# Sums over the two heads of a tile: one full TensorE matmul in place of a pair of 64 x 64 ones

### What does this kernel compute?

```python
kk = (k * k_k).astype(f32).reshape(hs)
kk = kk / jnp.maximum(jnp.sqrt(jnp.sum(kk * kk, axis=-1, keepdims=True)), 1e-12)   # key lengths
...
mean = jnp.mean(y, axis=-1, keepdims=True)                                          # centers
var = jnp.mean(jnp.square(y - mean), axis=-1, keepdims=True)                        # spreads
y = (y - mean) * lax.rsqrt(var + GN_EPS)
...
bonus = jnp.sum(r_h * k_h * r_k.astype(f32), axis=-1, keepdims=True) * v_h          # bonus sums
```

### What does the change do?

Each pair of 64 x 64 matmuls over the two heads of a tile becomes one matmul over all 128 partitions, with the whole of `bones` or `center` as weights. Semaphores, the order of the groups, the PSUM banks and the moving data stay. `per_tile(4, half, ...)` writes the same banks, 4 to 7, that `head_lengths(half)` wrote. The key lengths come to 8 matmuls of 272 columns instead of 16; each of the 15 groups of centers, spreads and bonus sums comes to 8 matmuls of 64 columns (16 in the last chunk) instead of 16.

```diff
-            def head_lengths(half):
-
-                for i in range(4):
-                    for rows in HEAD_ROWS:
-                        last = pe.matmul(ps[rows, 4 + i, 0:L], bones[rows, rows], rkr[rows, 4 * half + i, :], start=True, stop=True)
-                last.then_inc(pre_pe, 1)
-
...
             pe.wait_ge(pre_act, 7)
-            head_lengths(0)
+            per_tile(4, 0, lambda f, k: bones[:], lambda f, k: rkr[:, f, :], L)
             piece(4, 2, 5)
             pe.wait_ge(pre_act, 8)
-            head_lengths(1)
+            per_tile(4, 1, lambda f, k: bones[:], lambda f, k: rkr[:, f, :], L)
             piece(4, 5, 8)
...
-            def over_heads(b, lhs, rhs, c, done):
+            def whole_heads(b, lhs, rhs, c, done):
 
                 n = CHUNK_LENGTHS[c]
                 for f in range(RT):
-                    for rows in HEAD_ROWS:
-                        last = pe.matmul(ps[rows, b, C * f:C * f + n], lhs[rows, rows], rhs(f)[rows], start=True, stop=True)
+                    last = pe.matmul(ps[:, b, C * f:C * f + n], lhs, rhs(f), start=True, stop=True)
                 last.then_inc(done, 1)
 
             def centers(c):
                 pe.wait_ge(y_ready, c + 1)
-                over_heads(7, center, lambda f: kn[:, f, T0[c]:T0[c] + CHUNK_LENGTHS[c]], c, centered)
+                whole_heads(7, center[:], lambda f: kn[:, f, T0[c]:T0[c] + CHUNK_LENGTHS[c]], c, centered)
 
             def spreads(c):
                 pe.wait_ge(ysq_ready, c + 1)
-                over_heads(7, bones, lambda f: ysq[c][:, f, 0:CHUNK_LENGTHS[c]], c, spread_done)
+                whole_heads(7, bones[:], lambda f: ysq[c][:, f, 0:CHUNK_LENGTHS[c]], c, spread_done)
 
             def bonus_sums(c, b):
                 pe.wait_ge(bonus_keys_ready, c + 1)
-                over_heads(b, bones, lambda f: z[:, 12 + f, 1 + T0[c]:1 + T0[c] + CHUNK_LENGTHS[c]], c, bonus_done)
+                whole_heads(b, bones[:], lambda f: z[:, 12 + f, 1 + T0[c]:1 + T0[c] + CHUNK_LENGTHS[c]], c, bonus_done)
```

### What does the profiler show before the change?

How to read it: one execution, slowest core, us unless ns; L and a number is a source line. 1 busy time by engine, 2 the same in 40 slices (tenths; PEclk the granted TensorE clock), 3 DMA queues, 4 the chain that set the end, 5 groups by cost and what they waited for, 6 DMA issues and landing times.

```text
span 2428.2 us, 54209 instructions
## 1 busy us (share of the span) xinstructions
PE 2385.4 (98%) x21898; PEld 2294.9 (95%) x21898; DVE 1522.2 (63%) x1951; ACT 1038.2 (43%) x1292; POOL 167.3 (7%) x197
## 2 busy tenths in 40 slices
PE   7999999999999999999999999999999999999996
PEld 7999999999999999999889999899999999998896
DVE  6577665665866666565444666647767667664444
ACT  5543333344544443444444456555444344344442
POOL 2000000001400000000000310015000000000001
PEclk9999999999999999999999999999999999999998
DMA  7443222345455555555555473354555555555553
GB/s 240 153 163 123 82 89 91 112 142 183 148 191 181 184 182 180 186 183 183 189 186 189 148 252 131 117 179 154 191 185 179 190 184 179 191 186 188 190 185 104
DMA packets 116224, 406.04 MB, mean 167 GB/s; under 512 B 12624, under 2 KB 19760, under 8 KB 115824
## 3 DMA queue, kind: packets, MB, share of 16 engines
q1 hardware_dynamic: 109248, 392.22, 49.4%
q10 hardware_dynamic: 6832, 11.68, 1.4%
HBM read 401.69 MB, written 2.15 MB: 166 GB/s over the span
## 4 chain that ended last, share of the span: by engine, by line
PE 93%; DVE 4%; ACT 1%; issue 1%; ACTq 0%; DVEq 0%
PE ps L1637 17%; PE ps L1638 17%; PE ps L1639 17%; PE ps L1633 11%; PE ps L1635 6%; PE ps L1797 5%; PE ps L1786 2%; PE ps L1609 2%; PE ps L1610 2%; PE ps L1611 2%; PE ps L1788 2%; PE ps L1787 2%; DVE wl L899 1%; PE ps L2000 1%; DVE h L1382 1%; PE ps L2002 1%
## 5 line engine op out<-in xcount | busy, mean ns | idle before, releaser
L899 DVE TENSOR_TENSOR wl<-raw,wh 128x1024 fp32r<-128x1024 f32 x744 | 915.5, 1239 | 761.0 <-ACT wh L525 760.4
L525 ACT ACTIVATE wh<-raw 128x1024 fp32r<-128x1024 f32 x744 | 781.0, 1057 | 1036.0 <-PE ps L1639 558.6
L1637 PE MATMUL ps<-xh,wh 128*128 128x256 f32 (+2 forms) x3456 | 979.6, 283 | 18.9 <-DVE xl L924 18.2
L1638 PE MATMUL ps<-xl,wh 128*128 128x256 f32 (+2 forms) x3456 | 976.6, 283 | 0.0
L1639 PE MATMUL ps<-xh,wl 128*128 128x256 f32 (+2 forms) x3456 | 976.3, 282 | 0.0
L1637 PEld LDWEIGHTS ps<-xh,wh 128*128 128x128 f32 x3456 | 652.9, 189 | 22.5 <-DVE wl L899 16.2
L1638 PEld LDWEIGHTS ps<-xl,wh 128*128 128x128 f32 x3456 | 653.9, 189 | 0.2
L1639 PEld LDWEIGHTS ps<-xh,wl 128*128 128x128 f32 x3456 | 652.5, 189 | 0.0
L1633 PE MATMUL ps<-act,wh 128*128 128x512 f32 x1056 | 369.7, 393 | 0.0
L1635 PE MATMUL ps<-act,wl 128*128 128x256 f32 x1056 | 294.6, 279 | 0.0
L1633 PEld LDWEIGHTS ps<-act,wh 128*128 128x128 f32 x1056 | 197.8, 187 | 47.3
(11 more groups left out here) (270 smaller groups left out, 2749.9 us busy)
## 6 DMA issues: line engine op xcount, KB each, us to landing
raw<-in_gate_up SPq DMA_DIRECT2D x176, 512.0 KB, 3.8
raw<-in_down SPq DMA_DIRECT2D x176, 512.0 KB, 4.2
raw<-in_up SPq DMA_DIRECT2D x176, 512.0 KB, 3.8
raw<-in_w_in SPq DMA_DIRECT2D x104, 512.0 KB, 3.7
raw<-in_in SPq DMA_DIRECT2D x48, 512.0 KB, 3.7
raw<-in_w_out SPq DMA_DIRECT2D x32, 512.0 KB, 3.8
raw<-in_out SPq DMA_DIRECT2D x32, 512.0 KB, 3.7
bias<-bias_rows ACTq DMA_DIRECT2D x1, 4096.0 KB, 26.3
```

The source lines that it names most:

```text
L525: act.activation(wh[:, slot], raw[:, slot], ACT.Copy).then_inc(high_ready, 1)
L899: dve.tensor_tensor(wl[:, slot], raw[:, slot], wh[:, slot].bitcast(F32), ALU.subtract).then_inc(low_ready, 1)
L1637: pe.matmul(out, w_high, hi, start=(k == 0), stop=False)
L1638: pe.matmul(out, w_high, lo, start=False, stop=False)
```

### How fast was the old version?

| what | value |
|---|---|
| time, median of 3 runs | 2430.03 us (2429.96 to 2431.59) |
| the profiled execution: its time, its span | 2430.03 us, 2428.2 us |
| granted TensorE clock, mean | 0.997 of full speed |
| TensorE (PE) busy | 2385.4 us, 98% |
| VectorE (DVE) busy | 1522.2 us, 63% |
| ScalarE (ACT) busy | 1038.2 us, 43% |
| chain that ended last, by engine | PE 93%, DVE 4%, ACT 1% |

### Faster or slower?

The edit cost 0.51% of the run time.

| kernel | median us | lowest to highest | runs |
|---|---|---|---|
| before | 2430.75 | 2429.96 to 2431.59 | 5 |
| changed | 2443.23 | 2442.03 to 2444.03 | 5 |

The changed kernel is slower: ratio 1.0051, 95% interval 1.0040 to 1.0062. The span of the profiled execution went from 2428.2 to 2440.1 us, 11.9 us more.

A forecast was written before the change was run, and what follows sets the result against it. TensorE was taken to bound the kernel where the change acts: 2430.0 - 0.7 (key lengths) + 0.9 (fifteen groups) = 2430.2 us, and one switch less gives 2429.8 us, between 2426.0 and 2433.5.

The forecast's parts named there:

- That TensorE bounds this stretch: Between 283 and 530 us TensorE is busy 246.40 of 247 us; changed groups' gains or losses reach the end almost whole.
- 0.7 us gained at the key lengths: Two key-length halves, each 1.83 + 0.12 us instead of 1.98 + 0.32, gain 0.7 us.
- the 0.20 us of going back from 64 x 64 to full tiles: At the chunk groups, this return isn't saved but moves ahead of the group, for nearly all fifteen.
- The time of a full record of 64 columns: In the fifteen chunk groups: sixteen records at 62 ns take 0.99 us a group, 0.9 us more over all fifteen.
- That full loads hide behind a stream of 128 columns: Full 128-column records take at most 115 ns, so weight loads hide behind 108 ns of stream; behind 54 isn't shown.
- The strongest way to the other side: In the chunk groups, full loads don't hide: some 114 ns a record, 13 us more, 2443 us; chance of slower 0.11.
- a change of tiling less at the end of the last chunk: One switch less at the end of the last chunk brings 2430.2 us to 2429.8 us.

The follow-up runs named there:

- the first four kernels: One full matmul per group (2427.52 us), full key lengths alone (2430.39), 64 x 64 one head after the other (2442.18), 128 x 64 alternating (2432.84).

### Why was the prediction wrong?

The forecast was 2429.8 us, between 2426.0 and 2433.5, hardly a change; the kernel took 2443.23 us instead of 2430.75, ratio 1.0051 (95% interval 1.0040 to 1.0062).

**The main cause is the time of loading the weights.** In these groups a full float32 matmul shows as two records, and each record loads 128 weight columns. From one record to the next that takes 112 ns, with 16, 64 or 128 data columns: a group took 1.69 us with 16 data columns and 1.93 us with 64. The stream of 64 columns, some 54 ns, can't cover it. As pairs of 64 x 64 the same group took 0.93 us: a load of 64 weight columns takes 58 ns, and two of them run side by side because they go to different quadrants in turn. Three runs show it. With the weights loaded once for all eight tiles the group took 1.06 us and the kernel 2427.52 us, 15.7 us less than the changed one, for the same columns. With the 64 x 64 matmuls of the kernel before, but one quadrant loaded for all eight tiles before the other, the group took 1.68 us and the kernel 2442.18 us. With 128 rows and 64 weight columns, one half of the array loaded for all tiles before the other, the group took 1.83 us, 0.15 of it a change of tiling, and the kernel 2443.20 us, so it is the weight columns and not the rows; with the halves in turn the group took 1.08 us. The Trainium skill states it so, under "TensorE: Matmul & The Clock Gate", section "LDWEIGHTS (loading the stationary operand)": a load takes the number of weight columns divided by 1.2, in ns, whatever the number of rows. By that rule it is 107 ns for 128 and 53 ns for 64. The traces agree in kind, twice the columns for near twice the time and the rows without effect, but the steps they show are some 5 ns longer, 112 and 58 ns, and these decide.

Step by step:

- **That TensorE bounds this stretch (283 to 530 us, busy 246.4 of 247) and that its gains and losses reach the end: right.** The groups, counted with the matmul behind them, lost 12.6 us in the chain, the key lengths gained 0.7, and the span grew by 11.9 us. The clock was 1.00 there in both profiles.
- **0.7 us gained at the key lengths, whose eight full matmuls stream 272 columns: right.** Each half took 1.83 + 0.13 us instead of 1.98 + 0.32. With 272 data columns the stream, 1.83 / 8 = 229 ns for a record, covers the load of 112 ns. With the key lengths changed alone, the kernel took 2430.39 us beside 2431.05.
- **That the 0.20 us of going back from 64 x 64 to full tiles isn't saved but moves ahead of the group: right in kind.** The matmul behind a group fell from 0.32 to 0.18 us, and the first record of the group bears the change: 0.25 us instead of 0.112. The Trainium skill, "TensorEngine Tiling (Array Packing)", section "Key Properties", says that a change of tiling mode drains the engine; the 0.32 us behind the small tiles, where 0.12 is normal, agrees.
- **The time of a full record of 64 columns, put at 62 ns, a floor of 60 to 70 ns: wrong, and this is the step that failed.** It is 112 ns. With 62 ns the fifteen groups were to cost 0.9 us more; in the chain they cost 12.6 us more. The floor came from a group of four full records, two of 240 columns and two of 32 or fewer, that took 0.55 us: 202 ns were taken off for each of the long ones and the rest was halved, 73 ns. But the two short ones don't cost the same. Cut short at 42.50, 42.56 and 42.60 us, this piece of the kernel before reads:

```profile
42.13 0.41 PE ps L1654 x2
42.13 0.43 PE ps L1654 x3
42.13 0.55 PE ps L1654 x4
```

The third record took 0.02 us, since its weights had been loaded behind 240 columns; the fourth, behind 32 columns, had to wait for its own and took 0.12 us. Halving the sum mixed a hidden load with an open one. In the changed groups every load stands behind only 64 columns, so all are like the fourth.
- **That full loads hide behind a stream of 128 columns, and that this isn't shown for one of 54 ns: right.** The prediction read at most 115 ns a record from 46 of them in 5.30 us. With the 0.275 us of the last record taken off it is 5.025 / 45 = 112 ns, the step that 16 and 64 columns also have. So that row already held the time of a load, which is just longer than the stream of 107 ns. Four matmuls of 128 columns in place of eight of 64 took 1.09 us instead of 1.93, and the kernel 2429.57 us.
- **The strongest way to the other side, 114 ns a record and 2443 us, with a chance of 0.11 for slower: this is what happened in size, and the agreement is luck.** It was named with the wrong mechanism, a load of 60 ns that comes after the stream of 54. With 16 columns that would be 13 + 60 = 73 ns; it was 112. Stream and load do overlap, and the longer one decides.
- **That a change of tiling less at the end of the last chunk wins 0.4 us: right in size, and for two groups.** The last two groups, of 16 columns, stand among full matmuls. Ahead of them the pairs had cost 1.04 us instead of 0.93, behind them 0.32 instead of the 0.21 now, so some 0.2 us for each. It disappears in the loads, which make the two groups 1.1 us longer all the same.

### What carries over to other kernels?

A chain of float32 matmuls costs, for each record, the longer of its stream (0.84 ns a data column, from 229 ns for 272) and the next weight load (112 ns for 128 weight columns, 58 for 64), at the full clock. So joining two 64 x 64 tiles, which are loaded in turn, into one full tile doubles the load and loses time below some 134 data columns (an estimate, 112 / 0.84; pairs were measured here with 16, 64 and 272). Where short products share their weights, put them into one matmul: here one of 512 columns for eight of 64 took the group from 1.93 to 1.06 us and made the kernel 0.17% faster than the pairs (ratio 0.9983, interval 0.9973 to 0.9992). Before reading the price of a short matmul from a trace, look at what is loaded behind it, and compare the same tile size with two column counts: near equal times mean that the stream doesn't set them, as in the kernel before, where a group took 0.93 us with 64 columns and 1.04 us, a change of tiling included, with 16.

### What was not expected of the hardware?

Loads overlap between column halves that share all their rows: 32 records of 128 rows x 64 weight columns took 1.08 us in turns and 1.83 us one half after the other. The Trainium skill, "TensorE: Matmul & The Clock Gate", section "The mechanism", says in its list of what overlaps that a load overlaps with a running matmul only where the row group differs, and ahead of it that a load into a background weight buffer may go first as well. The traces here fit the second: loads overlapped in the same rows, and a full load hid behind a stream in the same tile as well (128 columns, 112 ns a record, where one after the other would be 107 + 112).

The granted clock fell for some us in the profiles of three of the kernels, around the last chunk. Window, length, busy time of TensorE with its records, and granted clock, for the kernel with two tiles in each matmul:

```profile
core 0: us, PE busy (x), PEclk, DMA share, GB/s
...
510.00:513.00 3.00, 3.00 (x99) 1.00 0.39 152
513.00:515.00 2.00, 2.00 (x17) 0.70 0.03 8
515.00:517.00 2.00, 2.00 (x12) 0.50 0.17 29
517.00:519.00 2.00, 2.00 (x11) 0.50 0.58 234
519.00:521.00 2.00, 2.00 (x13) 0.59 0.00 0
521.00:524.00 3.00, 3.00 (x27) 1.00 0.22 41
```

A granted clock of 0.50 is the lower of the two levels, 1.2 GHz. Ahead of the fall the engine worked through 99 short records in 3 us. The weight loads slow down with the clock: at 0.50 the eight records of 128 weight and 32 data columns at 515.49 us followed one another in steps of 213 ns instead of 112. The same dip stands in the profiles with one matmul for a group (0.50 at 513 to 515 us) and with alternating column halves (0.50 at 517 to 521 us), and in none of the other five, that of the kernel before among them (1.00 from 505 to 530 us). Over 500 to 560 us the mean clock was 0.94 with two tiles and with alternating halves and 0.97 with one matmul, which by 60 us x 0.06 and x 0.03 is an estimate of 3.6 and 1.8 us lost in these executions. It isn't a matter of the kernel alone. Of the 26 executions of the kernel before that ran beside the first four kernels, seven had a mean granted clock of 0.995 and took 2432.70 to 2433.94 us, and thirteen had 0.997 and took 2429.93 to 2431.10 us. Compared at 0.997, the kernel with two tiles took 2428.56 to 2429.99 us and the one with one matmul for a group 2425.88 to 2427.58 us. What brings the fall was not settled; it has no part in the loss of the changed kernel, whose clock was 1.00 there in the profile and whose ten executions with 0.997 took 2441.82 to 2442.73 us.
